# Turning the second pair's keys ahead of the prompt attention, with keys and values streamed in another order

### What is the reference?

```python
past_sel = caches['sel'][j][pt].reshape(pt.shape[0], nrows, 2, KV_HEADS, HEAD_DIM)
win_buf = caches['win'][j]
...
s = jnp.einsum('bqgrd,bqgkd->bqgrk', qg, ks, preferred_element_type=jnp.float32) * scale
p_s = _masked_softmax(s, smask)
o_s = jnp.einsum('bqgrk,bqgkd->bqgrd', p_s.astype(vs.dtype), vs)
...
s = jnp.einsum('bqgrd,bkgd->bqgrk', qg, kw, preferred_element_type=jnp.float32) * scale
p_w = _masked_softmax(s, wmask[None, :, None, None, :])
o_w = jnp.einsum('bqgrk,bkgd->bqgrd', p_w.astype(vw.dtype), vw)
```

### Which lines change?

Pair 1 is turned together with pair 0, in the same loop ahead of the prompt attention and with the same three PSUM banks, and copied by ScalarE. Inside the later loop the turns are now those of pair 2 (before round 0) and pair 3 (at the end of round 0); the end of round 1 has none. The list of tiles asks for the keys of pair 2 before the values of pair 0, and for the keys of pair 3 before the values of pair 1. The work done is the same.

```diff
-        for kv, tau in ((0, 0), (0, 1), (1, 0), (0, 2), (1, 1), (0, 3), (1, 2), (1, 3)):
+        for kv, tau in ((0, 0), (0, 1), (0, 2), (1, 0), (0, 3), (1, 1), (1, 2), (1, 3)):
             (tile_k, tile_v)[kv][tau] = len(stream)
...
         def j_keys(tau):
 
-            return J_SEL + 16 * (tau - 1)
+            return J_SEL + 16 * (tau - 2)
 
         def j_probs(tau):
-            return J_SEL + 12 * min(tau + 1, 3) + 4 * tau
+            return J_SEL + 12 * min(tau + 1, 2) + 4 * tau
...
# ScalarE
             def take_key0(g):
                 a.wait_ge(s_key0_turned, g + 1)
-                i, q = g // 4, g % 4
-                dst = TS[:, 0, i, q // 2, 512 * (q % 2):512 * (q % 2) + 512] if i < 2 else TW[:, 0, q // 2, q % 2, :]
+                tau, i, q = g // 12, g // 4 % 3, g % 4
+                dst = TS[:, tau, i, q // 2, 512 * (q % 2):512 * (q % 2) + 512] if i < 2 else TW[:, tau, q // 2, q % 2, :]
                 a.activation(dst, ps[:, 4 + g % 3, :], ACT.Copy).then_inc(s_key0_taken, 1)
...
-            for g in range(3, 12):
+            for g in range(3, 24):
                 take_key0(g)
...
# ScalarE and VectorE, each
-            take_keys(1)
+            take_keys(2)
             for tau in range(4):
...
-                if tau < 2:
-                    take_keys(tau + 2)
+                if tau < 1:
+                    take_keys(tau + 3)
...
# TensorE
-            for g in range(12):
-                i, q = g // 4, g % 4
+            for g in range(24):
+                tau, i, q = g // 12, g // 4 % 3, g % 4
                 if q == 0:
-                    wait_tile(pe, tile_k[0] + i)
+                    wait_tile(pe, tile_k[tau] + i)
                 if g >= 3:
                     pe.wait_ge(s_key0_taken, g - 2)
                 for j in range(4):
                     page, gp = (4 * (q % 2) + j, q // 2) if i < 2 else (4 * (q // 2) + j, q % 2)
                     ins = pe.transpose(ps[:, 4 + g % 3, 128 * j:128 * j + 128],
-                                       pages(tile_k[0] + i)[:, page, 128 * gp:128 * gp + 128], ident)
+                                       pages(tile_k[tau] + i)[:, page, 128 * gp:128 * gp + 128], ident)
...
-            pe.wait_ge(s_key0_taken, 12)
+            pe.wait_ge(s_key0_taken, 24)
...
             scores(0)
-            turn_keys(1)
+            turn_keys(2)
             for tau in range(4):
...
-                if tau < 2:
-                    turn_keys(tau + 2)
+                if tau < 1:
+                    turn_keys(tau + 3)
                 turn_out(tau)
```

### What does the profiler show before the change?

One profiled execution on the slowest core, in us unless ns is written; L12 is line 12 of the kernel. 1 busy time (PEld: TensorE's weight loads), 2 busy tenths in 40 slices (PEclk: granted clock), 3 DMA queues, 4 the chain that ended last, 5 costly groups with the idle time before them and its releaser, 6 DMA issues.

```text
span 2002.8 us, 33164 instructions
## 1 busy us (share of the span) xinstructions
PE 1876.5 (94%) x11935; PEld 1546.5 (77%) x11935; DVE 1407.4 (70%) x1944; ACT 1103.2 (55%) x1319; POOL 51.6 (3%) x95
## 2 busy tenths in 40 slices
PE   4889999869899999898999999999999999999996
PEld 3556666557899999897788888888888888888884
DVE  2433358552534434566998989989899898998985
ACT  2332225421332233433687778877788777887773
POOL 2100020020000000000000000000000000000000
PEclk9889979998999999998899999999999999999997
DMA  9666630186789874351799999999999999999990
GB/s 275 225 233 215 205 126 12 40 278 182 279 316 336 302 256 164 123 168 66 257 350 354 343 355 358 351 352 342 355 356 351 348 348 354 357 351 350 348 335 25
DMA packets 236650, 537.74 MB, mean 268 GB/s; under 512 B 13916, under 2 KB 34756, under 8 KB 236422
## 3 DMA queue, kind: packets, MB, share of 16 engines
q1 hardware_dynamic: 230114, 511.18, 71.9%
q0 software_dynamic: 5744, 24.85, 3.7%
q10 hardware_dynamic: 692, 0.35, 0.1%
HBM read 533.31 MB, written 11.35 MB: 272 GB/s over the span
## 4 chain that ended last, share of the span: by engine, by line
PE 87%; DVE 5%; SPq 2%; DMA 2%; issue 1%; ACT 1%; ACTq 0%; DVEq 0%; PEldq 0%
PE ps L2504 15%; PE ps L2468 10%; PE ps L2470 10%; PE ps L2469 10%; PE ps L1808 7%; PE ps L2274 6%; PE ps L2276 6%; PE ps L2275 6%; DMA ring<-in_w_ada 2%; PE ps L2416 2%; PE ps L1914 2%; PE ps L2003 2%; PE ps L2005 1%; PE ps L2004 1%; PE ps L2452 1%
## 5 line engine op out<-in xcount | busy, mean ns | idle before, releaser
L1746 DVE TENSOR_TENSOR wlo<-ring,whi 128x1024 fp32r<-128x1024 f32 x672 | 800.0, 1221 | 77.9 <-ACT whi L1026 46.5
L1026 ACT ACTIVATE whi<-ring 128x1024 fp32r<-128x1024 f32 x672 | 711.1, 1062 | 218.3 <-PE ps L2470 130.8
L2468 PE MATMUL ps<-whi,XTh 128*128 128x512 f32 x896 | 355.3, 397 | 3.0 <-DVE wlo L1746 3.0
L2470 PE MATMUL ps<-whi,XTl 128*128 128x512 f32 x896 | 350.7, 391 | 0.0
L2469 PE MATMUL ps<-wlo,XTh 128*128 128x512 f32 x896 | 350.3, 391 | 0.0
L1528 DVE TENSOR_TENSOR flo<-ring,fhi 128x2048 fp32r<-128x2048 f32 x42 | 96.2, 2292 | 164.6 <-ACT fhi L787 164.6
L2470 PEld LDWEIGHTS ps<-whi,XTl 128*128 128x128 f32 x896 | 168.8, 188 | 36.6
L2468 PEld LDWEIGHTS ps<-whi,XTh 128*128 128x128 f32 x896 | 168.8, 188 | 36.1 <-issue 3.4
L2469 PEld LDWEIGHTS ps<-wlo,XTh 128*128 128x128 f32 x896 | 169.0, 189 | 32.2
L787 ACT ACTIVATE fhi<-ring 128x2048 fp32r<-128x2048 f32 x42 | 80.3, 1914 | 155.3 <-PE ps L2276 155.2
L2504 PE MATMUL ps<-whi,actTh 128*128 128x512 f32 x448 | 141.3, 396 | 0.0
(11 more groups left out here) (386 smaller groups left out, 2808.1 us busy)
## 6 DMA issues: line engine op xcount, KB each, us to landing
ring<-in_w_moe_gu SPq DMA_DIRECT2D x224, 1024.0 KB, 7.0
ring<-in_w_moe_down SPq DMA_DIRECT2D x112, 1024.0 KB, 7.2
ring<-in_w_ada SPq DMA_DIRECT2D x48, 1024.0 KB, 6.3
ring<-in_w_ff_gu SPq DMA_DIRECT2D x28, 1024.0 KB, 7.5
ring<-in_w_ff_down SPq DMA_DIRECT2D x14, 1024.0 KB, 5.3
ring<-in_cache_sel_kv SPq DMA_DIRECT2D x96, 128.0 KB, 2.4
ring<-in_w_conv_in SPq DMA_DIRECT2D x12, 1024.0 KB, 5.0
ring<-in_w_nsa_in SPq DMA_DIRECT2D x10, 1024.0 KB, 7.0
```

Source lines behind the costliest of these rows:

```text
L1026: a.activation(whi[:, i % SPLIT, c0:c0 + HALF], ring[:, (T_MOE + i) % RING, c0:c0 + HALF], ACT.Copy).then_inc(s_split_hi, 1)
L1746: v.tensor_tensor(wlo[:, i % SPLIT, c0:c0 + HALF], ring[:, (T_MOE + i) % RING, c0:c0 + HALF], whi[:, i % SPLIT, c0:c0 + HALF].bitcast(F32) ...
L2468: pe.matmul(out, XTh[:, kc, :], hi, start=kc == 0, stop=False)
L2470: ins = pe.matmul(out, XTl[:, kc, :], hi, start=False, stop=kc == 7)
```

### How long did it take before?

| | us |
|---|---|
| median of 3 runs | 1997.77 (1997.26 to 2001.41) |
| profiled execution: its time | 2004.52 |
| profiled execution: its span | 2002.8 |
| TensorE busy | 1876.5 (94%) |
| VectorE busy | 1407.4 (70%) |
| ScalarE busy | 1103.2 (55%) |

### What was expected?

TensorE's order of work was taken to set the span, with the softmax chain pacing the last two rounds. 16.0 us gained less 6.8 us added gives 9.2 us off 1997.8: 1989 us expected, between 1984 and 1995.

### Did it help?

Faster: a run takes 0.53% less time than it did.

| | before | after |
|---|---|---|
| median, us | 1999.13 (1997.26 to 2001.41, 4 runs) | 1986.74 (1985.53 to 1990.09, 4 runs) |
| ratio | | 0.9947, 95% interval 0.9929 to 0.9966 |
| profiled execution: time | 2004.52 | 1990.09 |
| profiled execution: span | 2002.8 | 1988.4 |
| TensorE busy | 1876.5 (94%) | 1865.9 (94%) |

A forecast was written before the change was run, and what follows sets the result against it.

The forecast's parts named there:

- Cost ahead: Ahead of the prompt attention, twelve more groups of four key transposes wait only for ScalarE's copies and add 6.8 us.
- Gain in the rounds: With no turn ending the second round, the last round begins turning its probabilities near 436.7 instead of 452.68: 16 us earlier.
- the softmax chain of 10.3 us: In the last two rounds, the softmax chain sets the pace, 10.3 us from one round's turned probabilities to the next.
- The keys would be there in the new order: At the last pair's turn, the 6.18 us wait goes, as its keys are asked for one group earlier.
- One group earlier: In the new order of the stream, the last pair's keys are requested one group sooner and should be there.
- The way to a loss, values late behind the keys: In the last two rounds, third and fourth pairs' values queue behind keys, giving back 12 us: about 2001 us; slower overall: 0.03.

### Why was the prediction right?

The forecast was 1989 us (1984 to 1995), and 9.2 us off; the kernel takes 1986.74 us, and the ratio of 0.9947 is worth 10.6 us. **The main cause: the turn of the last pair's keys no longer stands at the end of round 1, where TensorE spent 26.4 us from one round's turned probabilities to the next; it now spends 10.4 us there.** That gives 16 us, of which 6.7 us are paid back ahead of the prompt attention. **Most of the net gain is the wait for late keys inside that turn:** 7.8 of 10.65 us in the traces, by the run with those keys asked for sooner (its runs as a whole show 4.6 us, 1.0 to 8.2). The work of the turn cost 8.1 us in the round and costs 6.7 us ahead, 1.4 us less, and 1.4 us more came behind the last turned probabilities.

- **Cost ahead, said to be 6.8 us: right.** The stage from the first key transpose to the first prompt scores grew from 10.07 to 16.79 us, 6.7 us. With pair 0's keys turned twice and nothing else changed, the same stage took 16.09 us, 6.0 us more, and the kernel was 7.6 us slower (4.8 to 10.4). The prompt attention kept its length, 79.3 us.
- **Gain in the rounds, said to be 16.0 us, with the softmax chain of 10.3 us as the new pace: right.** The two last rounds begin to turn their probabilities 10.42 and 10.32 us after the round before. Counted from the first scores of the loop, the last round's came 77.21 us later before and 61.18 us later after. The turn took 16.6 us (422.49 to 439.09); without it the 26.4 us would leave 9.8 us, where 10.4 us were measured after, so it had covered only some 0.6 us of the softmax. The chain is the pace only just: in the third round TensorE now waits 0.37 us for it, in the last 3.12 us. With pair 3's keys left out altogether, the kernel before got 15.4 us faster (11.4 to 19.4).
- **What the 16 us are made of: two halves.** The prediction took the work of the turn and the wait inside it as one sum; the runs part them. Twelve groups put back at the same place of the changed kernel, with no wait for data, made the 10.42 us 17.91: the work is 7.5 us in that trace. The kernel before, with pair 3's keys asked for about 8 us sooner and its turn left in place, went from 26.38 to 18.56 us: the wait for late keys, with the lower clock behind it, is 7.8 us, and the 8.1 us down to 10.42 us are the work.
- **The keys would be there in the new order: right, but the reason given was thin.** "One group earlier" does not say why they had been late, nor whether one group is enough; that it was enough is partly luck. Before the change the queue that issues them read sixteen page numbers into registers between its issues, eight of them from 409.65 to 414.53 us, 4.9 us or 0.61 us each. The Trainium skill, in "DMA: Bandwidth & Descriptors", section "Latency and other measured facts", gives about 600 ns as the floor of a tensor_load. The trace has 0.61 us from one read to the next, near that figure, but the load itself took 265 ns, less than half of it. After the change eight of these reads ran from 307.1 to 311.4 us, in the prompt attention, while the queue had to wait for a place in the ring anyway, and the other eight by 398.4 us; pair 3's keys are out by 403.6 us, for a turn at 406.71. With all sixteen numbers read ahead in the kernel before, its keys were out 4.3 us after the round had begun to turn its probabilities and not 12.1 us after, the wait of 6.2 us was gone, and the kernel was 4.6 us faster (1.0 to 8.2).
- **The way to a loss, values late behind the keys: did not happen here, but lies close.** In the changed kernel no product of the rounds waits for values. With the new order and the old turns the kernel was 13 us slower than before (one wait of 14.4 us for values); with the early turn and the old order it was 21 us slower (waits of 16.4, 5.4 and 7.4 us for keys and values). Neither half of the change is worth anything alone. The new order fits because tiles are then read in the order in which they are streamed: pair 1's keys give up their three places ahead of the prompt attention, and pair 2's keys and pair 0's values are issued from 286.1 to 307.0 us, long before the rounds.
- **A term left out: 1.4 us.** The last product with the values ran 2.83 us and not 4.52 us, at a granted clock of 1.00 and not 0.62. A wait ahead of the projection took some of that back, and from the last turned probabilities to the projection 1.4 us were gained. The forecast of 9.2 us was short by this: the traces give 10.65 us.

For the two halves run alone I had sizes wrong by more than half: 5 us expected for the wait of 14.4 us, and 10 to 12 us over the changed kernel for rounds that took 32 us more. Part of it is the page numbers: I had counted about 4 us of queue time for a key tile, and with its eight reads it is about 9 us. The rest was not taken apart.

No run tried the change together with page numbers read early. With the reads alone moved, in the kernel before, one trace from the first key transpose to the first FFN product took 210.62 us, against 210.45 us after the change and 221.10 us before. Whether moving the turn still pays once the reads are early is therefore open; by the rows above it would be worth an estimated 1.4 us (8.1 less 6.7 us).

### What carries over to other kernels?

A ring that is filled in one order and read in another can make an out-of-order read wait for its neighbours; move the read and the place in the stream together, and look for each wait at the point of issue in the queue and not only at the engine that idles. Before work is moved out of a loop, ask what it covered: here next to nothing, as 16.6 us from the turn's first transpose to the scores behind it gave back 16.0 us. Price the work at its new place too, and keep it apart from waits that can be removed without moving anything. Small register reads in a DMA queue took as long here as issues do (0.61 us each, and 0.50 us for each of eight issues in 3.98 us); read ahead what is known ahead.

### What did the runs show of the hardware?

The part ahead of the first key transpose has the same instructions in the kernel before, in the changed one and in the runs with pair 0 turned twice and with the turn put back, and it took 286.08, 282.17, 276.25 and 275.95 us. So spans of two single traces can differ by 10 us with no change at all; only stages counted from a common instruction could be compared. Its waits for DMAs differ too: the longest one for cached pages is 11.6 us in the trace before and 17.0 us in the one after.

The clock at the start of the prompt attention was not the same in all traces, though TensorE came from the same kind of transposes. Stretches from its first scores, before, with pair 0 turned twice, and without pair 3's keys (columns: busy us and count of PE, PEld, DVE, ACT, POOL, then granted clock, DMA share, GB/s):

```profile
296.00:307.00 11.00, 9.88 (x43) 4.97 (x44) 7.52 (x23) 5.05 (x18) 1.51 (x3) 1.00 0.52 173
```

```profile
292.00:304.00 12.00, 11.66 (x29) 5.24 (x30) 7.15 (x21) 4.79 (x18) 1.65 (x4) 0.57 0.49 165
```

```profile
291.70:303.00 11.30, 11.25 (x25) 4.75 (x26) 6.66 (x20) 4.30 (x16) 1.42 (x3) 0.54 0.52 170
```

At 0.57 and 0.54 most of the stretch ran at 1.2 GHz in place of 2.4 GHz, and the prompt attention took 82.75 and 85.95 us in place of 79.3. In all three the granted clock was 1.00 over the last key transposes ahead, and TensorE then stood idle for the same 0.81 and 0.52 us. What set it off there is open; no run tried it.
